# Attention and the mixing stage in one block, with the results halved head by head in the last steps

## The diff under test

- `attention_stage` and `mix_and_ffn_stage` fill one common block, which the new function `attention_to_output` opens. So there is no drain, no barrier and no block entry between them; each engine has one branch there, from its attention code to its mixing code, where it had two.
- Five waits take the barrier's place. TensorE starts mixing when the new semaphore `split_lo` has counted all six low parts of the result. SyncE and ScalarE wait until the samples' values (ScalarE also their results) are done before they fetch what overwrites the samples' buffers. GpSimd waits for `split_lo` before its second and third weight tile.
- The result is halved in other pieces. Columns 256 to 1039 (`EARLY`) go head by head: ScalarE at the end of steps 29 to 32, VectorE at the end of steps 30 to 33. Columns 128 to 255 (`NEXT`) and the samples' 34 columns (`OWN`) of all heads follow in steps 33 and 34; the last 128 columns as before.
- `ahead.hi(0)` to `ahead.hi(2)` move from steps 29 to 31 to steps 30 to 32.
- The samples' items stay where they were.

The diff, with the new indentation left out:

```diff
-def attention_stage(nc, core, hd, ahead):
+def attention_stage(nc, core, hd, ahead, block):
...
+    SPLIT = STEPS - 4
+    EARLY, NEXT, OWN = slice(128 * SHORT, TP), slice(128, 128 * SHORT), slice(TP, TW)
...
-    with nc.Block() as block:
...
         # scalar, at the end of step t
-                if STEPS - 4 <= t < STEPS - 1:
-                    ahead.hi(act, t - (STEPS - 4))
-                if t in (STEPS - 1, STEPS):
-                    if t == STEPS - 1:
+            if SPLIT <= t < SPLIT + G:
+                g = t - SPLIT
+                if g == 0:
+                    act.wait_ge(normed, NT - SHORT)
+                else:
+                    ahead.hi(act, g - 1)
+                act.activation(core.rh[:, g, EARLY], raw[:, g, EARLY], ACT.Copy).then_inc(split_hi, 1)
+            if t == STEPS:
                         act.wait_ge(normed, NT - 1)
                         act.wait_ge(s_valued, 2 * (NGRP + 1))
                         act.wait_ge(s_result, 2)
                         act.wait_ge(padded, 1)
-                    for g in range(2 * (t - STEPS + 1), 2 * (t - STEPS + 1) + 2):
-                        act.activation(core.rh[:, g, 128:TW], raw[:, g, 128:TW], ACT.Copy).then_inc(split_hi, 1)
+                act.activation(core.rh[:, :, NEXT], raw[:, :, NEXT], ACT.Copy)
+                act.activation(core.rh[:, :, OWN], raw[:, :, OWN], ACT.Copy).then_inc(split_hi, 1)
...
         # gpsimd
             ahead.lo(pool, 0)
             pool.wait_ge(valued, STEPS)
+        pool.wait_ge(split_lo, G + 2)
             for n in range(1, 3):
                 ahead.lo(pool, n)
...
         # vector, at the end of step t
-                if t in (STEPS - 1, STEPS):
-                    for g in range(2 * (t - STEPS + 1), 2 * (t - STEPS + 1) + 2):
+            if SPLIT < t <= SPLIT + G:
+                g = t - SPLIT - 1
                         dve.wait_ge(split_hi, g + 1)
-                        dve.tensor_tensor(core.rl[:, g, 128:TW], raw[:, g, 128:TW], core.rh[:, g, 128:TW].bitcast(F32),
-                                          ALU.subtract)
-            norm(NT - 1, 2)
+                dve.tensor_tensor(core.rl[:, g, EARLY], raw[:, g, EARLY], core.rh[:, g, EARLY].bitcast(F32),
+                                  ALU.subtract).then_inc(split_lo, 1)
+            if t == STEPS + 1:
             dve.wait_ge(split_hi, G + 1)
-            dve.tensor_tensor(core.rl[:, :, 0:128], raw[:, :, 0:128], core.rh[:, :, 0:128].bitcast(F32), ALU.subtract)
+                for at in (NEXT, OWN):
+                    ins = dve.tensor_tensor(core.rl[:, :, at], raw[:, :, at], core.rh[:, :, at].bitcast(F32), ALU.subtract)
+                ins.then_inc(split_lo, 1)
+        norm(NT - 1, 2)
+        dve.wait_ge(split_hi, G + 2)
+        dve.tensor_tensor(core.rl[:, :, 0:128], raw[:, :, 0:128], core.rh[:, :, 0:128].bitcast(F32), ALU.subtract)\
+            .then_inc(split_lo, 1)
+
+    return Handover(split_lo, G + 2, s_valued, 2 * (NGRP + 1), s_result, 2)
...
-def mix_and_ffn_stage(nc, core, wm):
+def mix_and_ffn_stage(nc, core, wm, block, attention):
...
-    with nc.Block() as block:
...
         # sync
+        sp.wait_ge(attention.s_valued, attention.sample_values)
             fetch_d(1, 1)
...
         # tensor
+        pe.wait_ge(attention.split_lo, attention.splits)
             for t in range(2 * KB):
...
         # scalar
+        act.wait_ge(attention.s_valued, attention.sample_values)
+        act.wait_ge(attention.s_result, attention.sample_results)
             gates(0)
             gates(1)
...
+def attention_to_output(nc, core, hd, ahead):
+    with nc.Block() as block:
+        attention = attention_stage(nc, core, hd, ahead, block)
+        mix_and_ffn_stage(nc, core, ahead.w, block, attention)
```

More of the change, by code:

```diff
@@ L1703, in diagonal @@
         return raw[p, :, a:a + 16].rearrange("p g (b t) -> p g b t", t=DS), src
-    with nc.Block() as block:
[L1707 to L1757, removed]
-                    if k == qb:
-                        last.then_inc(valued, 1)
-            def spread_inverses(b, bank):
-                n = rows_of(end_of(b))
-                pe.wait_ge(inverted, b + 1)
-                if bank == 5:
-                    pe.wait_ge(evicted, end_of(b) + 1)
-                else:
-                    pe.wait_ge(masked, 2 * STEPS)
-                for g in range(G if b else 1):
-                    last = pe.transpose(core.flat(bank, 512)[:, n * g:n * g + n],
-                                        inv[0:n, g, :, :].rearrange("p v d -> p (v d)"), ident[0:n, 0:n])
-                last.then_inc(spread, 1)
-            def sample_item(y):
-                sg, x = divmod(y, ITEMS)
-                if x == 0:
-                    after(pe, s_result, sg)
-                    out = core.flat(6, NS)
-                    pe.matmul(out, place[96:128, sg, :], hd.smask[96:128, SQ:SSW], start=True, stop=False,
-                              tile_position=(96, 0))
@@ new lines, in _, with gather, gathers @@
+    @block.gpsimd
+    def _(pool):
+        def gather(m, b4):
+            sg, y = divmod(m, 8)
+            slot, grp = 4 * (m % 2) + b4, y % 4
+            a = (4 * sg + b4) * NGA + grp
+            pool.indirect_dma_start(
+                out=got[slot][:], out_offset=None, in_=keys if y < 4 else values_,
+                in_offset=bass.IndirectOffsetOnAxis(ap=core.rows[:, a:a + 1], axis=0),
+            ).then_inc(gathered[slot], 16)
+        def gathers(y):
+            sg, x = divmod(y, ITEMS)
+            r, what = divmod(x - 1, 3)
+            grp, half_of = divmod(x - VT0, 2)
+            if 0 < x < 25 and what == 1 and r % 2:
+                m = 8 * sg + r // 2 + 2
+                pool.wait_ge(keys_turned, 2 * (NGRP * sg + r) + 2)
@@ L2114, in mix_and_ffn_stage @@
-def mix_and_ffn_stage(nc, core, wm):
+            if VT0 <= x and half_of == 1 and grp < NGRP and grp % 2 and 8 * sg + grp // 2 + 6 < 16:
+                m = 8 * sg + 4 + grp // 2 + 2
+                pool.wait_ge(s_valued, (NGRP + 1) * sg + grp + 1)
+                for b4 in range(4):
+                    gather(m, b4)
+        for m in range(2):
+            for b4 in range(4):
+                gather(m, b4)
+        pool.memset(raw[:, :, TOK:TW], 0.0).then_inc(padded, 1)
+        for t in range(STEPS + 2):
+            for x in range(PARTS):
+                for y in items(t, x):
+                    gathers(y)
```

1640 lines of the change are left out of this document (839 added, 801 removed).

## The computation

```python
a = attend(q, k, v, qi, ki, wi)                 # sparse attention, prompt and samples
mixed = jax.nn.sigmoid(ga) * (a @ w_pa) + jax.nn.sigmoid(gb) * (b @ w_pb)
x = x + mixed @ w_o
hn2 = rms_norm(x, norm2)
ua, ub = jnp.split(hn2 @ ffn_up, 2, axis=-1)
ua_c, ffn_new = causal_dwconv(ua, ffn_prev, ffn_conv_w)
x = x + (jax.nn.silu(ua_c) * ub) @ ffn_down
```

## The kernel as it stood

| | us |
|---|---|
| median of three runs | 1995.86 |
| the three runs | 1995.86, 2006.49, 1994.51 |
| profiled execution | 1978.71 |
| its span, first to last instruction | 1976.3 |
| TensorE busy in the span | 1802.1 (91%) |
| VectorE, ScalarE, GpSimd busy | 1100.8, 506.7, 586.0 |

### One profiled run, no edit

How to read it: one execution, slowest core, us unless ns; L and a number is a source line. 1 busy time by engine, 2 the same in 40 slices (tenths; PEclk the granted TensorE clock), 3 DMA queues, 4 the chain that set the end, 5 groups by cost and what they waited for, 6 DMA issues and landing times. The chain is left out here.

```text
span 1976.3 us, 28433 instructions
## 1 busy us (share of the span) xinstructions
PE 1802.1 (91%) x11467; PEld 1690.3 (86%) x11467; DVE 1100.8 (56%) x1868; ACT 506.7 (26%) x735; POOL 586.0 (30%) x318
## 2 busy tenths in 40 slices
PE   4858899899999659988769999999999999999997
PEld 3734899899999637665559999999999999999997
DVE  3373776889986978866435345434334344433335
ACT  3253011111111035654532232111111111111215
POOL 0417133221222041132226114334333332322430
PEclk6888999999999869999869999999999999999998
DMA  7105211122221032243537111111111111111102
GB/s 247 38 7 171 54 43 38 57 85 71 86 78 42 2 109 86 86 172 122 167 112 252 43 33 54 43 42 42 53 42 42 42 42 42 53 42 32 43 16 88
DMA packets 130264, 144.42 MB, mean 73 GB/s; under 512 B 15773, under 2 KB 110333, under 8 KB 129765
## 3 DMA queue, kind: packets, MB, share of 16 engines
q1 hardware_dynamic: 113288, 77.39, 13.6%
q0 software_dynamic: 11920, 46.35, 6.8%
q10 hardware_dynamic: 4978, 19.59, 2.7%
HBM read 123.74 MB, written 19.13 MB: 72 GB/s over the span
## 5 line engine op out<-in xcount | busy, mean ns | idle before, releaser
L226 PE MATMUL ps<-act_hi,w_hi 128*128 128x358 f32 (+1 forms) x1080 | 243.0, 334 | 13.2 <-POOL act_lo L458 7.8
L226 PE MATMUL ps<-act_lo,w_hi 128*128 128x358 f32 (+1 forms) x1080 | 238.2, 329 | 0.0
L226 PE MATMUL ps<-act_hi,w_lo 128*128 128x358 f32 (+1 forms) x1080 | 238.0, 329 | 0.0
L542 POOL TENSOR_TENSOR w_lo<-w_raw,w_hi 128x1024 fp32r<-128x1024 f32 (+1 forms) x57 | 139.8, 2456 | 323.5 <-ACT w_hi L537 308.9
L226 PE MATMUL ps<-x_gain_hi,w_hi 128*128 128x358 f32 x1056 | 231.4, 327 | 0.0
L226 PE MATMUL ps<-x_gain_hi,w_lo 128*128 128x358 f32 x1056 | 231.2, 327 | 0.0
L226 PE MATMUL ps<-x_gain_lo,w_hi 128*128 128x358 f32 x1056 | 230.6, 326 | 0.0
L1041 DVE TENSOR_SCALAR_CACHE_REDUCE count_junk<-scores,candidate 128x384 uint8<-128x384 f32 (+6 forms) x217 | 200.9, 990 | 0.0
L226 PEld LDWEIGHTS ps<-act_hi,w_hi 128*128 128x128 f32 (+1 forms) x1080 | 186.1, 190 | 15.1 <-issue 11.1
L2696 DVE TENSOR_TENSOR xt<-xt,ps 128x1074 f32<-128x1074 f32 x88 | 112.1, 1274 | 144.8 <-PE ps L226 144.8
L226 PEld LDWEIGHTS ps<-act_lo,w_hi 128*128 128x128 f32 (+1 forms) x1080 | 187.4, 190 | 1.0
(11 more groups left out here) (393 smaller groups left out, 3210.2 us busy)
## 6 DMA issues: line engine op xcount, KB each, us to landing
w_raw<-in_ffn_up SPq DMA_DIRECT2D x44, 512.0 KB, 3.8
w_raw<-in_w_in SPq DMA_DIRECT2D x32, 512.0 KB, 3.8
w_raw<-in_ffn_down SPq DMA_DIRECT2D x12, 512.0 KB, 3.4
w_odd_raw<-in_ffn_down SPq DMA_DIRECT2D x10, 512.0 KB, 3.4
x_save<-xt SPq DMA_DIRECT2D x1, 4296.0 KB, 12.7
mix_b<-row ACTq DMA_DIRECT2D x8, 537.0 KB, 3.5
sig_a<-row ACTq DMA_DIRECT2D x8, 537.0 KB, 2.9
sig_a_in<-sig_a ACTq DMA_DIRECT2D x8, 537.0 KB, 4.4
```

The source lines that it names most:

```text
L226: last = pe.matmul(core.acc(out_set)[0:rows, c, :], w(k), b(k)[:, c * CH:(c + 1) * CH], start=(k == 0 and n == 0), stop=(k == kblocks - 1 ...
L542: eng.tensor_tensor(self.core.wl[slot][:, 0:width], self.core.wr[slot][:, 0:width], self.core.wh[slot][:, 0:width].bitcast(F32), ALU.subtr ...
```

## Forecast, written ahead of the run

TensorE's own work was taken to bound everything after its first mixing matmul, which waited for GpSimd's drain at the barrier. Seam 7.7, last piece 0.8 and earlier `norm` 0.6 give 9.1 us off 1995.86: 1986.8, range 1978 to 1996.

## Measured

Run time went down by 0.64%.

| | before | after |
|---|---|---|
| median, first chip (10 runs each) | 1996.59 | 1983.82 |
| lowest and highest | 1989.61, 2007.59 | 1976.24, 1991.92 |
| ratio, 95% interval | | 0.9936 [0.9914, 0.9958] |
| profiled execution | 1978.71 | 1978.52 |
| its span | 1976.3 | 1976.4 |

The account below looks back on a forecast made before the run.

Parts of the forecast that it names:

- What bounds: From TensorE's first mixing matmul at 1016.65 on, TensorE's own work sets the end; an earlier start moves everything forward equally.
- The seam, 7.7 us: Between attention and mixing: the 7.79 us barrier gap behind VectorE's last piece becomes a semaphore handover of 0.05 us.
- The last piece, 0.8 us: VectorE's last piece of the split at attention's end takes 0.69 us instead of 1.46, with GpSimd no longer beside it.
- The earlier `norm`, 0.6 us: In attention's last steps, the last `norm` starts at 1005.43, behind `evict`, not 1006.03, behind VectorE's wide pieces.
- The pushed steps, 1.35 us: Steps 31 and 32: VectorE's `low`, slowed beside GpSimd's moved weight tile, plus a piece make its next copy 1.35 us late.
- What costs nothing: At mixing's start, GpSimd's two later weight tiles (12 us of cover) and ScalarE's `gates` loads (4.6 us) delay nothing.
- rival 1: A stall at the branch from attention to mixing, up to 5.6 us: gain only 6.2 us, 1989.7; chance 0.07.
- rivals 2 and 3: TensorE's clock at mixing's start: already up, 1984.3, chance 0.08; or staying at 1.2 GHz, up to 2025, chance 0.04.
- The total: Whole kernel: median 1995.86 less 9.1 us gives 1986.8, range 1978 to 1996; chance of the forecast 0.72.
- forecast span of 1967: The profiled execution of the kernel after was to have a span of 1967 us.

Follow-up runs that it names:

- second pair: Kernels before and after, each run again unchanged: 988.38 and 979.50 us from TensorE's turn of step 30 to the end; after against before 0.9951.
- two variants: Kernel before with GpSimd's second and third low weight tiles moved behind the barrier, ratio 0.9966; the same also without GpSimd's wait for the last `values`, 0.9955.
- second profile: Profile of an unchanged repeat, from turn of step 30 to first mixing matmul: 29.51 us for the kernel before, 20.45 us for the kernel after.
- low halves behind the barrier: Kernel before with only GpSimd's second and third low halves of the mixing weights moved behind the kept barrier: ratio 0.9966, 23.83 us turn to first matmul.

## Review

### Why the prediction was right

- **What bounds.** Right: behind the first mixing matmul TensorE sets the end, and 9.8 us at the start arrive at the end (turn to end: 989.83 to 979.73, 10.1 us; in the second pair 988.38 to 979.50, 8.9 us).
- **The seam, 7.7 us.** Right: the gap behind VectorE's last piece went from 7.79 to 0.06 us. What I could not name, why GpSimd's drain outlasts its work by 5.3 us, is the drain's own price at this block end (5.29 and 5.27 us in two variants). The change doesn't take it away but moves it to the end of the common block, where nobody waits for it (last section).
- **The last piece, 0.8 us.** The piece is 0.69 us, as forecast. That it needed GpSimd's wait holds only in part: without the wait it takes 0.90.
- **The earlier `norm`, 0.6 us.** VectorE's last piece starts 20.93 us behind the turn before and 19.66 after, 1.3 us earlier; against the second profile of before (turn to first matmul 29.51) the whole stretch is 9.1 us shorter, exactly the forecast, and 0.6 is left for this term. The other 0.7 us are those that the first profile of before lost in step 31 at the lower clock. So the sum measured 9.1 to 9.8, and the forecast, worked out from the first profile, missed that pair by the 0.7 us that no term of it held.
- **The pushed steps, 1.35 us.** The size was near, the cause wrong. The last turn stands 12.08 us behind the turn of step 30, where it stood 11.25 in the first profile of before and 10.57 in the second: 0.8 to 1.5 us late. VectorE's `low` did wait for GpSimd, 1.63 us, but the steps are as long without that meeting. ScalarE's weight half and piece set them. So a blocked VectorE cost nothing here, since another engine was later. The Trainium skill ("SBUF — State Buffer", SBUF: two separate sides) says that GpSimd and a VectorE operation with two inputs in SBUF take a shared pair of ports as a lock, so that the later one is blocked until the other's instruction is over; the 1.63 us beside GpSimd and the 0.42 without it agree.
- **What costs nothing.** Right: no wait in front of product 2, none for the `gates`.
- **The branch (rival 1).** No stall: 0.06 us from the last piece to the matmul with one branch, 0.31 with barrier and two. The rule that the prediction cited from the Trainium skill ("Runtime: NRT & Kernel Launch", Instruction fetch mechanics) has no visible price in these runs.
- **The clock (rivals 2 and 3).** In the kernel after 16 matmuls from 1017.05 to 1022 stand at a granted clock of 0.50, that is 1.2 GHz, and then 48 in 8.00 us at 0.95, nearly as before. Neither rival came. The windows of the kernel after (stretch, us, each engine's busy time with its instructions, clock, DMA):

```profile
1017.05:1022.00 4.95, 4.92 (x16) 4.93 (x17) 0.00 (x0) 0.00 (x0) 4.69 (x2) 0.50 0.94 335
1022.00:1030.00 8.00, 8.00 (x48) 8.00 (x48) 1.27 (x1) 0.00 (x0) 2.53 (x1) 0.95 0.67 194
```

- **The total.** Forecast 1986.8; measured 1983.82, and within the range. That alone says little, since the range went up to 1996, where no change at all would have stood; what bears the account is the 9.1 to 9.8 us in the profiles. The medians' 12.8 us in the first comparison and 9.8 in the second both have the forecast 9.1 inside their intervals; that the first median came 3 us below the forecast is scatter of the runs as far as these show. The forecast span of 1967 for the profiled execution did not come, because that execution reached the turn of step 30 10.2 us later, most of it from the stage of the index keys.

### What to carry to other kernels

Where a stage ends in a barrier, look which engine's drain ends last and when it can start: an engine with late side work pays its drain on everyone's path. Taking that work behind the barrier and letting the drain start early won nearly as much here as taking the barrier away. Read the price of a drain from its own record at that block end: within one program GpSimd's differed from next to nothing to 5.3 us. Before an overlap of two engines is counted as a loss, look which engine the next step waits for. And where the last operand arrives in parts, let the first product begin with the columns that are ready.

### What the runs showed of the hardware

- GpSimd's drain at the end of attention takes 5.3 us beyond its last work, also with nothing on the engine for 14 us before it (5.29 us). At six other block ends of the kernel before it ends within some 0.1 us of GpSimd's last work, or takes under 0.05 us by itself. The end of the last block shows that the work just ahead of the drain isn't the cause. These are the drain and GpSimd's last rows, first in the kernel before, where this block holds mixing and ConvFFN, then in the kernel after, where it holds attention too:

```profile
L2192 POOLq DRAIN  x1: 7426/7426/7426, 1906.2 to 1906.2; - x1
...
1908.74 4.76 POOL L2598 TENSOR_TENSOR w_lo<-w_raw,w_hi 128x1024 fp32r<-128x1024 f32 x2
```

```profile
L2776 POOLq DRAIN  x1: 12665/12665/12665, 1906.7 to 1906.7; - x1
...
1909.21 4.75 POOL L2620 TENSOR_TENSOR w_lo<-w_raw,w_hi 128x1024 fp32r<-128x1024 f32 x2
```

The same two tiles are followed by 0.1 us of drain before (to 1913.63) and by 5.4 us after (to 1919.37), so the 5.3 us go with the block that holds attention. In that block GpSimd starts 64 gathers (32 of keys, line 1975, and 32 of values). The stage of the index keys has 32, and its drain outlasts GpSimd's work by 2.7 us (188.24 + 6.98 = 195.22 to 197.91); the six others have none. That is 0.08 us for each gather in both, but no run changed their number, so it is not shown that the gathers are the cause.

- ScalarE's and VectorE's drains end with their last operation (0.66 and 0.71 us beside operations of 0.63 and 0.69).
- TensorE's clock rises at different points of the same start of mixing. The 918 matmuls took 153.93 us before and 152.83 in its second profile, 153.97 after and 153.18 in its second profile, and 152.84 with the low halves behind the barrier; these rows are the start of the last of them, three matmuls in a row, slow up to the fourth row:

```profile
1039.71 1.24 PE L226 MATMUL ps<-attention_hi,w_hi 128*128 128x358 f32 x3 [5.76 <-PEq L1705]
1040.74 1.10 PE L226 MATMUL ps<-attention_lo,w_hi 128*128 128x358 f32 x3
1041.64 1.10 PE L226 MATMUL ps<-attention_hi,w_lo 128*128 128x358 f32 x3
1042.53 0.87 PE L226 MATMUL ps<-attention_hi,w_hi 128*128 128x358 f32 x3
1043.24 0.65 PE L226 MATMUL ps<-attention_lo,w_hi 128*128 128x358 f32 x3
```

Ten slow matmuls in place of the eighteen of both first profiles, at 0.14 us each, are the 1.1 us between 153.97 and 152.84. What decides the point stays open. TensorE's pause before mixing does not by itself: it was 11.53 us in both profiles of the kernel before, and the first has eighteen slow matmuls, the second ten. So up to 1.1 us of a difference in the column to the end can be this.
